# First FFN of a decoder layer on eight cores: two token blocks share one pass of the gate and up weights

**Profile.** How to read it: one execution, slowest core, us unless ns; L and a number is a source line. 1 busy time by engine, 2 the same in 40 slices (tenths; PEclk the granted TensorE clock), 3 DMA queues, 4 the chain that set the end, 5 groups by cost and what they waited for, 6 DMA issues and landing times.

```text
span 2711.5 us, 44562 instructions; the slowest of 8 cores (2678.9 to 2711.5 us)
## 1 busy us (share of the span) xinstructions
PE 2314.3 (85%) x13976; PEld 1153.4 (43%) x13976; DVE 1209.4 (45%) x2452; ACT 860.6 (32%) x2150; POOL 393.2 (15%) x815
## 2 busy tenths in 40 slices
PE   2999789799999999998988977777788689788996
PEld 1445344344444444444545433343343244344553
DVE  2334233355455455553454334434442543745341
ACT  1122122344344453443444354232031131124210
POOL 1010110111111111123344112111001000000100
PEclk9999899899999999999999998898899899899998
DMA  6989997655555545348678784669569534543432
GB/s 138 180 160 210 215 253 172 202 175 150 186 169 170 166 156 188 136 121 201 141 149 183 207 244 132 182 157 238 153 156 211 197 136 152 203 179 129 161 117 92
DMA packets 108817, 465.59 MB, mean 172 GB/s; under 512 B 21456, under 2 KB 34384, under 8 KB 73136
## 3 DMA queue, kind: packets, MB, share of 16 engines
q1 hardware_dynamic: 68192, 317.60, 34.5%
q0 software_dynamic: 40400, 145.15, 28.2%
HBM read 470.30 MB, written 102.31 MB: 211 GB/s over the span
## 4 chain that ended last, share of the span: by engine, by line
PE 56%; DMA 20%; issue 7%; DVE 7%; ACT 6%; SPq 2%; POOL 1%; DVEq 0%; ACTq 0%; POOLq 0%
PE ps L1314 20%; PE ps L1334 15%; DMA arena<-w_gu 6%; DMA wscr<-arena 4%; PE ps L1350 4%; PE ps L2476 2%; ACT arena L1612 2%; DMA o_kv<-arena 2%; PE ps L2433 2%; DMA arena<-wscr 2%; PE ps L1300 1%; DMA arena<-w_d 1%; SPq L2758 1%; DVE arena L1773 1%; DVE arena L1656 1%
## 5 line engine op out<-in xcount | busy, mean ns | idle before, releaser
L1314 PE MATMUL ps<-arena 128*128 128x512 bf16 x4224 | 972.0, 387 | 96.2 <-DMA arena<-w_gu 55.6
L1314 PEld LDWEIGHTS ps<-arena 128*128 128x128 bf16 x4224 | 409.1, 99 | 589.1 <-issue 150.0
L1334 PE MATMUL ps<-arena 128*128 128x512 bf16 x2200 | 494.8, 384 | 12.3 <-DMA arena<-w_d 12.1
L1672 DVE SCALAR_TENSOR_TENSOR arena<-arena,ps 128x512 f32<-128x512 f32 x264 | 181.3, 687 | 466.0 <-ACT arena L1525 466.0
L1334 PEld LDWEIGHTS ps<-arena 128*128 128x128 bf16 x2200 | 214.0, 99 | 271.4 <-issue 30.3
L1525 ACT ACTIVATE arena<-ps 128x512 f32<-128x512 f32 x264 | 158.1, 599 | 527.7 <-PE ps L1314 517.3
L1656 DVE SCALAR_TENSOR_TENSOR arena<-arena 128x1024 bf16<-128x1024 f32 (+1 forms) x136 | 173.7, 1281 | 225.4 <-POOL arena L1857 224.9
L1612 ACT ACTIVATE arena<-ps,arena 128x256 bf16<-128x256 f32 x384 | 176.9, 474 | 230.1 <-DVE arena L1773 230.1
L1678 DVE TENSOR_TENSOR arena<-ps,arena 128x512 bf16<-128x512 f32 x264 | 182.2, 690 | 62.9 <-PE ps L1314 52.9
L1512 ACT ACTIVATE arena<-arena 128x1024 bf16<-128x1024 f32 x136 | 143.1, 1053 | 174.5 <-DVE arena L1690 42.9
L1855 POOL TENSOR_SCALAR arena<-arena 128x1 f32<-128x1 f32 x136 | 27.2, 200 | 1048.9 <-ACT arena L1512 1041.5
(11 more groups left out here) (212 smaller groups left out, 2255.5 us busy)
## 6 DMA issues: line engine op xcount, KB each, us to landing
arena<-wscr SPq DMA_DIRECT2D x171, 1024.0 KB, 6.0
wscr<-arena SPq DMA_DIRECT2D x42, 1024.0 KB, 11.7
arena<-w_gu POOLq DMA_DIRECT2D x33, 1024.0 KB, 14.2
arena<-hs SPq DMA_DIRECT2D x30, 512.0 KB, 14.5
arena<-wscr SPq DMA_DIRECT2D x18, 768.0 KB, 4.5
arena<-w_d POOLq DMA_DIRECT2D x12, 1024.0 KB, 12.2
arena<-xo SPq DMA_DIRECT2D x17, 512.0 KB, 13.6
hs<-arena POOLq DMA_DIRECT2D x17, 512.0 KB, 9.2
```

The source lines that it names most:

```text
L1314: ins = e.matmul(self.ps[f.i][:, 0:512], lhsT=wv[:, w, k, col], rhs=self.uT1[:, k, 0:512], start=(k == 0), stop=(k == 7))
L1334: ins = e.matmul(self.ps[f.i][:, :], lhsT=self.hT[:, s.f0 + k, x * 128:(x + 1) * 128], rhs=wv[:, k, :], start=(s.part == 0 and k == 0), st ...
L1672: e.scalar_tensor_tensor(out=t[:, 0:512], in0=t[:, 0:512], scalar=1.0, in1=self.ps[g.i][:, :], op0=ALU.add, op1=ALU.mult).then_inc(self.fr ...
```

**Old kernel.**

| | us |
|---|---|
| median of 3 runs | 2711.98 (2710.14 to 2725.19) |
| the profiled execution | 2712.99 |
| its span, slowest core (4) | 2711.5 |
| TensorE busy in it | 2314.3 (85%) |
| VectorE, ScalarE busy | 1209.4 (45%), 860.6 (32%) |
| mean granted TensorE clock, core 4 | 0.951 |

**Computes.**

```python
def swiglu_half(x, norm_g, w_gate, w_up, w_down):
    u = rmsnorm(x, norm_g)
    return x + 0.5 * ((jax.nn.silu(u @ w_gate) * (u @ w_up)) @ w_down)

def decoder_layer(x, pos, attn_a, attn_b, mem_k, mem_v, ffn1, mix, cross, ffn2):
    h = swiglu_half(x, *ffn1)
    q_a, k_a, v_a, q_b, k_b, v_b, g_a, g_b = project_mixers(h, pos, mix_norm, w_in)
    ...
mk_p, mv_p = memory_kv(mem_prompt, mem_kv_norm[l], w_mem_k[l], w_mem_v[l])
```

**Change tried.** Blocks 0 and 1 go through the gate/up jobs together. Steps 0 to 3 of block 0 come first; then two steps of block 1 and two of block 0 by turns, so that each job is used by block 0 and, two jobs later, by block 1, and is loaded once. `reach` lets a step of block 0 look two jobs ahead and not three. Block 0 has its own `uTb` and `hTb`. Both down parts follow, block 2's norms in the first and block 0's mixer norms in the second; then block 0's keys and values and the memory's.

The down weights are no longer loaded with a cast: twelve DMAs on GpSimd's queue (`wc`, half a job each) cast them from DRAM to DRAM during block 1's gate/up steps, and every use reloads them on SyncE's queue. Only gate/up jobs are stored early.

In the opening SyncE's queue loads one gain and block 0's tiles. GpSimd issues the first two jobs when block 0's second tile has landed; SyncE issues block 1's tiles when job 0 has landed. Masks, rotary table, sinks, second gain and memory tiles move to block 1's step 1, the memory norms to its steps 6 to 10. There are 13 token buffers at first and not nine. The first nine norms put their squares into buffers of their own, and the wait on the transposes of two norms before moves to VectorE.

```diff
-        j.passing = name in ("gu1", "d1") and (name, g) not in self.passed
-        j.first = j.passing or (name, g) not in self.scr
+        j.pre = name in PRE
+        j.first = not j.pre and (name, g) not in self.scr
...
     def plan_gu(self, b, f, wname):
-        if s.jj == 0:
+        if b.i == 1 and wname == "gu1":
+            b.job = self.blocks[0].jobs[f // 2]
+        elif s.jj == 0:
             b.job = self.pl.job(wname, f // 2, 4096)
+            b.jobs.append(b.job)
...
+    def plan_memory(self, f):
+        if f == 1:
+            self.step("const").at = 1
+            ...
+        if f in (6, 8):
+            ...
+    def first_two(self, h, o):
+        self.step("const").at = 0
+        self.plan_load(h)
+        self.plan_load(o)
+        for n in self.norm1(h):
+            self.plan_na(n)
+        for n in h.n1:
+            self.plan_nb(n)
+            self.plan_nc(n)
+        n = self.norm1(o)
+        for f in range(4):
+            self.plan_gu(h, f, "gu1")
+            for x in ((0,), (1,), (2, 3), (4,))[f]:
+                self.plan_na(n[x])
+                if x:
+                    self.plan_nc(n[x - 1])
+                self.plan_nb(n[x])
+        self.plan_nc(n[4])
+        for f in range(NF):
+            self.plan_gu(o, f, "gu1")
+            self.plan_memory(f)
+            if f in (1, 3, 4, 6, 8, 9, 11, 12, 14, 16, 17, 19):
+                self.plan_wc(o.gu[-1].u)
+            if f % 2 and f + 4 < NF:
+                self.plan_gu(h, f + 3, "gu1")
+                self.plan_gu(h, f + 4, "gu1")
...
+        self.first_two(bl[0], bl[1])
+        self.plan_load(bl[2])
+        self.down_block(bl[0], self.norm1(bl[2]))
+        self.down_block(bl[1], self.normm(bl[0]))
+        self.plan_qkv(bl[0])
+        for x in range(4):
+            self.plan_mk("mk" if x < 2 else "mv", x % 2)
+        self.plan_v4(bl[0], 1)
...
     def pool(self, e):
         e.dma_start(out=self.identb, in_=self.ident_d[:, :]).then_inc(self.s_c[0], 16)
-        e.dma_start(out=self.masks, in_=self.masks_d[:, :, :]).then_inc(self.s_c[1], 16)
         e.memset(self.mhalf, -0.5).then_inc(self.s_const, 1)
+        self.pool_at = 0
+        e.wait_ge(self.s_x[self.blocks[0].tiles[1].slot], 16)
+        self.pool_ahead(e, self.pl.jobs[0], 2)
...
+    def reach(self, s):
+        return NW - 1 if s.kind == "gu" and s.b.i == 0 else NW
...
     def sp_ahead(self, e, job, n):
                 self.w_free(e, j)
+                if j.pre:
+                    e.wait_ge(self.s_dc[j.g // 3], 16 * 6)
+                    src = self.wpre[j.name][j.g, :, 0:j.n]
...
     def sp_ld(self, e, s):
         t = s.t
+        if t is self.blocks[1].tiles[0]:
+            self.wjob(e, self.pl.jobs[0])
...
+    def pool_wc(self, e, s):
+        name, g = CASTS[s.n // 2]
+        n = KCS[g % 3] * 512
+        r = slice(64 * (s.n % 2), 64 * (s.n % 2) + 64)
+        self.filled(e, s.after)
+        e.dma_start(out=self.wpre[name][g, r, 0:n], in_=self.w[name][g, r, 0:n]).then_inc(self.s_dc[g // 3], 16)
```

More of the change, by code:

```diff
@@ L348, in semaphores @@
         self.s_cc = sem("memory_cast")
+        self.s_dc = [sem("down_weights_cast%d" % i) for i in range(2)]
         self.s_mskc = sem("memory_mask")
@@ L391, in plan_na, with plan_nb, before @@
         n.i = len(self.norms)
+        n.early = n.i < 9
+        if n.i >= 2 and self.norms[n.i - 2].uT is not None and not n.early:
+            self.plan_nc(self.norms[n.i - 2])
+        self.norms.append(n)
+        self.step("na").n = n
+    def plan_nb(self, n):
         if n.i >= 2 and self.norms[n.i - 2].uT is not None:
             self.plan_nc(self.norms[n.i - 2])
[L394 to L398, removed]
         self.step("nb").n = n
+    def before(self, n):
+        return self.norms[n.i - 2].tr if n.i >= 2 else None
     def plan_nc(self, n):
@@ L423, in plan_gu @@
         b.gu.append(s)
[L424 removed]
+        if s.jj == 1 and b.i:
             s.job.done = (self.full[s.last.i], s.last.k)
@@ L608, in norm1 @@
     def norm1(self, b):
-        b.n1 = [self.new_norm(t, GFFN1, self.uT1, 128 * x, [(self.s_x[t.slot], 16 * t.nload)]) for x, t in enumerate(b.tiles)]
+        b.n1 = [self.new_norm(t, GFFN1, b.uT, 128 * x, [(self.s_x[t.slot], 16 * t.nload)]) for x, t in enumerate(b.tiles)]
         return b.n1
@@ L645, in sample_slot @@
             self.slot_sample()
[L647 to L655, removed]
+    def plan_memory(self, f):
+        if f == 1:
+            self.step("const").at = 1
+            self.memn, self.memt = [], []
+            for x in range(2):
+                t = Rec()
+                t.src, t.row = self.xm, 128 * x
+                t.slot, t.after = self.xfree.pop(0)
+                t.nload = self.pl.nth(("x", t.slot))
+                self.step("ld").t = t
+                self.memt.append(t)
+        if f in (6, 8):
+            x = f // 2 - 3
+            t = self.memt[x]
             n = self.new_norm(t, GMEMKV, self.MU, 128 * x, [(self.s_x[t.slot], 16 * t.nload)])
@@ L1653, in dve_nb @@
         e.wait_ge(self.s_rstd, n.i + 1)
+        if n.early and n.i >= 2:
+            self.filled(e, self.before(n))
         i, k = n.gs
@@ L1938, in sp_ahead @@
             if j.first:
-                if j.store and j.name in ("gu1", "d1"):
+                if j.store and j.name in ("gu1",):
                     e.wait_ge(self.s_w[j.slot], j.ready)
```

176 lines of the change are left out of this document (97 added, 79 removed).

**Estimate beforehand.** It took TensorE's idle and low-clock time before block 2 as the bound: 23.0 + 27.5 + 160.9 + 40.4 + 50.3 + 27.6 = 329.7 us instead of 380.5, 50.8 less, so 2661; forecast range 2652 to 2670, wider range 2646 to 2684.

**Effect.** The edit saved 1.4% of the run time.

The change takes 2682.99 us (median of six runs, lowest 2675.81) where the kernel before, run beside it, takes 2720.63. The ratio is 0.9862, with a 95% interval of 0.9839 to 0.9884: 37.5 us less, faster by 1.4%. The forecast was 50.8 us less and 2661. So the sign and the place were right, and about a quarter of the gain did not come.

A forecast was written before the change was run, and what follows sets the result against it.

The forecast's parts named there:

- What bounds the kernel: Whole kernel: TensorE is busy 85% of 2711.5 us; only its idle time or time at lower clock can be won.
- Opening 23.0: Up to the first FFN matmul: 23.0 us instead of 53.7, norms hidden under the first weight load; bounds 20 and 26.
- Front 27.5: Block 0's steps 0 to 3, until block 1's step 0: 27.5 us, held by norms queued behind steps.
- The rival of the late tiles: Front: block 1's tiles land 8.0 us apart, one per cast job, block 1 starts at 69; 2680, chance 0.13.
- Alternating part 160.9: Alternating gate/up steps of blocks 1 and 0: 158.9 us of work plus 2 of waits, loads hidden by 2.8 us.
- the cast's 3.6: Alternating part: a half-job DRAM-to-DRAM cast ahead of a load takes 3.3 to 3.6 us of engine time, under 7.7.
- the DMA-bound rival: Alternating part becomes DMA-bound: loads need 18.4 us, waits 22 us instead of 2, so 2681; chance 0.10.
- Down parts 90.7: Down parts of blocks 0 and 1: 40.4 us instead of 42.85 and 50.3 instead of 64.8.
- Keys, values, memory 27.6: Block 0's keys and values and the memory's: 27.6 us instead of 29.6, as the 4.0 us wait for w_mk halves.
- Gain carried unchanged: From block 2 on: order and work are the same, so the 50.8 us gain was carried to the end.
- w_gu waits under 5 us: Sign of being right: after the first load, TensorE's waits for gate/up weights total under 5 us.
- landing over 15.6 us after issue: Sign of being wrong: gate/up loads land over 15.6 us, one round of the alternating part, after issue.

The follow-up runs named there:

- experiment 7: The changed kernel with all norms' squares in the two shared buffers again and block 0's norms tile by tile; ratio 0.9888 to the kernel before.
- experiment 6: The changed kernel with block 1's five token tiles issued straight behind block 0's, without waiting for the first weight job; ratio 0.9855 to the kernel before.
- experiment 2: The changed kernel without DRAM-to-DRAM casts: down weights cast at first use by block 0's down part and stored; ratio 0.9902 to the kernel before.
- experiments 5 to 7: Three variants of the changed kernel, casts at the same places; the first reorders block 1's norms among block 0's front steps, ratio 0.9899 to the kernel before.
- experiment 3: The changed kernel with the same twelve casts issued behind the gate/up load of their round; run twice, ratio 0.985 to the kernel before in the second.
- experiment 8: The changed kernel with casts behind the loads and the memory's keys and values between the down parts; ratio 0.9814 to the kernel before, median 2658.78.
- 9: As experiment 8, with block 0's value load planned after block 2's gate/up steps; ratio 0.9821 to the kernel before.
- experiment 4: The changed kernel with the same twelve casts in pairs, ahead of every other gate/up load; one execution, no ratio, lowest time 2685.26.

**Why the prediction was right in sign and short in size.**

**What bounds the kernel: right.** TensorE's standing still in the opening and at low clock in the last down part was the time to be won; of the 37.8 us at block 2's start 27.7 come from the opening, 18.8 from the down parts and 2.6 from keys, values and memory, and gate/up takes 11.3 back.

**Opening 23.0: right**, 23.4 in the mean, 22.4 to 25.0 by core. The load was late by 1.75 us on core 2 behind the last norm, so norms and load end nearly together: experiment 7 makes the norms later and 6 the load, and each moves the start. That the norms are hidden is near a tie, which the forecast did not say.

**Front 27.5: right**, 28.3 in the mean and 29.44 on core 2. The mechanism was as written, norms behind steps, with a first wait on a tile's landing (3.69 us). The rival of the late tiles fell: 8.6 to 10.9 us to landing and not 8 us each. That spacing came, in the trace before, with cast after cast in flight; here only job 1 is, and with both jobs in flight (experiment 6) the five landed between 15 and 34 us. The rule of the Trainium skill ("DMA: Bandwidth & Descriptors", section "Queues, rings and completion order"), that a DMA engine goes round robin between the queues that have work, fits both: what it costs a transfer hangs on how long the other queue has work.

**Alternating part 160.9: this is the step that failed**, with its term for the load, "lands about 2 + 3.6 + 7.2 = 12.8 us later", "hidden, by 2.8 us". The median was 14.7 and the two worst on core 2 were 17.97 and 19.90, beyond a round of 15.6. Of the three terms the cast's 3.6 was mis-sized. Without casts a load landed in 8.9 us (experiment 2), where 2 + 7.2 make 9.2, though no row of the forecast shows the 2 by itself; with a cast at most 1.0 us ahead it took 16.5 in the mean, 7.6 more (5.8 to 6.9 more in experiments 5 to 7), and with one 5.3 us ahead 13.6, 4.7 more. The 3.6 was half of a load's engine time, "certainly less than 7.7", the cast's landing when issued alone; right behind it the load paid most of the 7.7. Besides, the sum had one cast ahead of each load, and twelve casts over eleven rounds, issued by steps of block 1 and not by rounds, put two before one of them. What inside the queue makes it so stays open. Measured on core 2 it is 172.35; waits of 8.02 for w_gu, and 2 x 1.6 us at the lower clock behind them, are 11.2 of the 11.4 us by which it is over; in the mean of the cores it is 169.4. With the casts behind the loads it is 160.3 on every core, so the rest of the stage's sum was right. The size is half of the upper bound, 22 us, which the DMA-bound rival took; its mechanism was another. It was not the amount of DMA work: with nearly as many bytes in the same queue at nearly the same share (62.2% against 63.0%) and the order turned, the waits are gone (experiment 3). The mean that I had taken for all loads hid that one load sets the time of its round. A smaller slip has no weight: "6.7 us a job" is 6.5 by its own figures (86.1% of 97 us for 13.42 MB), and the sum went by 7.2.

**Down parts 90.7: right**, 89.1, without any wait for a reload. **Keys, values, memory 27.6: right**, 28.0, and by the mechanism: the wait for w_mk fell from 4.9 to 2.0 us in the mean of the cores. Core 2, with 3.7, is one of two on which it hardly fell.

**Baseline.** 380.5 us was core 4, the slowest; the mean of the cores was 376.0. What made core 4 the slowest in a spread of 33 us (2678.9 to 2711.5) did not stay with it. Of the 13 us between the forecast of 50.8 and the 37.8 measured at block 2, 4.5 are this, and 9.3 the gate/up term, with the other terms adding to 0.8 the other way.

**Gain carried unchanged: nearly.** 3.2 us are given back by block 3, nothing behind it. Block 2's gate/up waits for a reload (5.51 us at 379.44 on core 2). Two candidates have each been moved: the memory's work (experiment 8: 86.0) and the value load (9: 82.8, the span did not change). But the same kernel gave 84.1 and 80.2 in its two executions (experiment 3), with 3.5 and 0.1 us of wait for a reload in the mean, so neither experiment decides it. What makes it stays open; not tried was moving the row stores of block 1's tokens.

**Chances.** The range 2646 to 2684 holds 2683 by 1 us, which is luck as much as foresight: it is at the edge, where the rivals DMA-bound (2681) and late tiles (2680) stood, and neither of them is what happened. The forecast's own range, 2652 to 2670, was missed. Of what would show it right, "w_gu waits under 5 us" was broken on five cores of eight (3.8 to 8.9, mean 6.3), and "block 2's first step at 322 to 338" on four (342.3 to 343.9, mean 338.2). Of what would show it wrong, "landing over 15.6 us after issue" was met, and so was a larger wait behind block 2 (2.3 us for a reload in the mean, 0.1 before). The lines on w_gu named the error.

**What to carry to other kernels.**

When a transfer with slack is added to a queue that also carries one without, put it behind the one that is waited for: the same twelve casts cost 9.8 us of gate/up ahead of the loads; behind them they cost nothing there and 2.5 us in the down parts, which wait for what the casts write. Test a schedule with its worst round and not with its mean: lay the issues of a queue in order of time and look for the load with other work right in front of it. And compare stages as means over the cores; a forecast made from the slowest core alone carries that core's bad luck as if it were work to be saved.

**What the runs showed of the hardware.**

- Within GpSimd's queue a transfer that is issued first lands first, nearly at the cost of the other: on core 2 1 MB loads 14.7 us and half-job casts 8.7 in the one order, 9.3 and 13.4 in the other. In the mean of all cores a load took 8.9 us with no casts (experiment 2, four cores), 16.5 with a cast at most 1.0 us ahead (14.7 to 15.8 in experiments 5 to 7), 18.2 with a pair ahead (experiment 4).
- A wait of 3.2 or 4.8 us in the middle of dense matmuls cost 1.6 us more behind it: 48 matmuls of 512 columns in 12.1 and 12.2 us, granted clock 0.87 behind the first, against 10.5 at 1.00.
- A cast from DRAM to DRAM of 512 KB (as written; float32 read) landed in 8.7 us in the median beside gate/up loads, 7.7 with cached keys before; I had not expected the two to be so near.
- With eight cores on the same program, a change of some 38 us at one stage moved the spans by 6.5 (core 2) to 64.8 us (core 4) in single executions; the mean over the cores, 34.7, agreed with the 34.6 at block 3.
